# Attention values of two heads in column halves of one PSUM bank, with the softmax sums in a bank of their own

**Profile.** How to read it: one execution, slowest core, us unless ns; L and a number is a source line. 1 busy time by engine, 2 the same in 40 slices (tenths; PEclk the granted TensorE clock), 3 DMA queues, 4 the chain that set the end, 5 groups by cost and what they waited for, 6 DMA issues and landing times.

```text
span 711.7 us, 11715 instructions; the slowest of 8 cores (704.5 to 711.7 us)
## 1 busy us (share of the span) xinstructions
PE 620.0 (87%) x3162; PEld 247.7 (35%) x3224; DVE 343.7 (48%) x579; ACT 408.8 (57%) x529; POOL 243.8 (34%) x289
## 2 busy tenths in 40 slices
PE   3699879997689999999797999998899899859991
PEld 1256423333233333333332333333333333313440
DVE  2288811346443334365557252456663424772255
ACT  0165579863576675767464666675668586422211
POOL 4277530111121332313324143334333232354346
PEclk9999989999899999999998999999999999988996
DMA  8889476584235363446562764445675432335302
GB/s 138 136 126 139 62 85 110 91 160 58 66 48 101 62 105 45 75 61 114 95 123 57 131 107 63 61 66 97 151 230 81 62 66 54 63 131 121 56 2 118
DMA packets 41615, 66.15 MB, mean 93 GB/s; under 512 B 13776, under 2 KB 15952, under 8 KB 41296
## 3 DMA queue, kind: packets, MB, share of 16 engines
q0 software_dynamic: 21232, 38.31, 38.2%
q1 hardware_dynamic: 20320, 27.09, 12.9%
HBM read 95.04 MB, written 8.52 MB: 145 GB/s over the span
## 4 chain that ended last, share of the span: by engine, by line
PE 61%; DVE 11%; issue 9%; DMA 8%; ACT 8%; POOL 2%; DVEq 1%; SPq 0%; ACTq 0%; POOLq 0%
PE PS L256 60%; ACT PT L265 3%; DVE E L799 2%; DMA D<-E 2%; DMA SZ<-ws 2%; DMA R<-den 2%; DVE SS L388 2%; DVE WR L268 1%; ACT WR L265 1%; DMA XT<-xT 1%; DVE SZ L268 1%; POOL R L268 1%; POOL SM L268 1%; ACT G L265 1%; DVE G L271 1%
## 5 line engine op out<-in xcount | busy, mean ns | idle before, releaser
L265 ACT ACTIVATE PT<-PS 128x1024 bf16<-128x1024 f32 (+1 forms) x304 | 295.3, 1016 | 123.3 <-PE PS L256 122.6
L256 PE MATMUL PS<-XT,WROT 128*128 128x512 bf16 x873 | 223.9, 389 | 5.5 <-DVE G L271 3.3
L256 PE MATMUL PS<-PT,VX 128*128 128x512 bf16 (+3 forms) x669 | 162.0, 358 | 28.7 <-DVE E L799 18.8
L256 PEld LDWEIGHTS PS<-XT,WROT 128*128 128x128 bf16 x896 | 87.7, 100 | 111.8 <-issue 20.0
L268 POOL TENSOR_TENSOR T<-G 128x512 bf16<-128x512 f32 x32 | 42.6, 1332 | 153.6 <-DVE G L271 122.1
L256 PEld LDWEIGHTS PS<-PT,VX 128*128 128x128 bf16 x688 | 52.4, 98 | 123.0 <-issue 92.2
L271 DVE SCALAR_TENSOR_TENSOR G<-G,PS 128x512 f32<-128x512 f32 x64 | 43.3, 686 | 103.1 <-PE PS L256 96.0
L268 POOL TENSOR_TENSOR R<-R,SZ 128x512 f32<-128x512 f32 x32 | 38.1, 1192 | 148.2 <-DMA R<-den 145.3
L256 PE MATMUL PS<-QB,KB 64*128 64x512 bf16 x512 | 81.7, 386 | 6.7 <-ACT PT L265 4.4
L268 DVE TENSOR_TENSOR SZ<-E,R 64x512 bf16<-64x512 f32 x64 | 59.3, 927 | 52.9 <-POOL R L268 49.2
L265 ACT ACTIVATE G<-PS,CVH 128x512 f32<-128x512 f32 x64 | 44.1, 688 | 60.1 <-PE PS L256 55.2
(11 more groups left out here) (64 smaller groups left out, 399.0 us busy)
## 6 DMA issues: line engine op xcount, KB each, us to landing
WROT<-wg POOLq DMA_DIRECT2D x100, 256.0 KB, 6.0
R<-den SPq DMA_DIRECT2D x64, 128.0 KB, 3.9
T<-x SPq DMA_DIRECT2D x8, 512.0 KB, 5.7
out<-T SPq DMA_DIRECT2D x8, 512.0 KB, 3.3
QB<-x SPq DMA_DIRECT2D x6, 512.0 KB, 4.8
out<-QB SPq DMA_DIRECT2D x6, 512.0 KB, 3.2
SZ<-ws POOLq DMA_DIRECT2D x8, 256.0 KB, 8.1
XT<-xT POOLq DMA_DIRECT2D x2, 1024.0 KB, 10.6
```

The source lines that it names most:

```text
L256: s.op("pe", lambda e: e.matmul(out, lhsT=lhsT, rhs=rhs, start=start, stop=stop, skip_group_check=skip), reads=reads, writes=writes)
L265: s.op("act", lambda e: e.activation(out=out, in_=in_, func=func, **kw), reads=reads, writes=writes)
```

**Starting point.**

| what | value |
|---|---|
| time, median of 3 runs | 714.71 us (713.57 to 788.83) |
| profiled execution: its time, its span | 713.28 us, 711.7 us (slowest of 8 cores; the others from 704.5) |
| TensorE matmul busy | 620.0 us, 87% of the span, granted clock 0.965 on this core |
| ScalarE, VectorE, GpSimd busy | 408.8, 343.7, 243.8 us |
| VectorE, `E` copies from PSUM | 64, mean 681 ns, 41.0 us |
| VectorE, `SZ` from `E` and `R` | 64, mean 927 ns, 59.3 us |
| GpSimd, `R` times `SZ` | 32, mean 1192 ns, 38.1 us |
| GpSimd, `T` (`MT`) from two `G` | 32, mean 1332 ns, 42.6 us |
| chain that ended last | TensorE 61%, VectorE 11%, issue 9%, DMA 8%, ScalarE 8%, GpSimd 2% |

**Reference program.**

```python
h = x @ w_in
qa, ka, va, za, qb, kb, vb, zb, ga, gb = jnp.split(h, IN_OFFSETS, axis=-1)
ya = windowed_sink_attention(qa, ka, va, sink_a)      # softmax over |t-s| <= 128, with ALiBi, plus a sink in the sum
ya = (ya * jax.nn.silu(za)) @ w_proj_a
qh = axial_rope(rms_norm_heads(qb, qnorm_b), row_idx, col_idx)
kh = axial_rope(rms_norm_heads(kb, knorm_b), row_idx, col_idx)
yb = blockwise_global_attention(qh, kh, vb)           # softmax over all 2048 keys
yb = (yb * jax.nn.silu(zb)) @ w_proj_b
y = (sigmoid(ga + b_gate_a) * ya + sigmoid(gb + b_gate_b) * yb) @ w_out
out = layer_norm(DN_ALPHA * x + y, ln_g, ln_b)
```

**Patch.** The values of both heads of a pair go to the two 64-row halves of one bank (`XBK`), as two matmuls with 64 weight columns each; `VX` holds no ones any more. The sums are separate matmuls of 32 columns of ones into 32-row quarters of bank `YBK`, two heads times even and odd steps, issued for four steps at a time. The epilogue multiplies the value bank by the gate straight from PSUM on VectorE, ScalarE copies the sums, and the two partial sums are added in `rec`; the GpSimd gate step is gone. `PT` has 6 slots, `G` 5 buffers. `MT` is added on VectorE. The layer norm's scale, gain and bias are two VectorE operations per tile.

```diff
-        VX = sb("VX", [128, 16, 384], BF16)
+        VX = sb("VX", [128, 16, 256], BF16)
+        ONES = sb("ONES", [128, 32], BF16)
...
-        PT = sb("PT", [128, 4, 2, 512], BF16)
-        G = sb("G", [128, 3, 512], F32)
-        E = sb("E", [128, 3, 2, 512], F32)
-        R = sb("R", [128, 2, 512], F32)
-        D = sb("D", [128, 3, 8], F32)
+        PT = sb("PT", [128, 6, 2, 512], BF16)
+        G = sb("G", [128, 5, 512], F32)
+        O = sb("O", [128, 3, 512], F32)
+        R = sb("R", [128, 3, 512], F32)
+        D = sb("D", [128, 3, 2, 8], F32)
...
         def s_copy(t, bk):
-            vdst = VX[:, t, :].rearrange("p (g s d) -> p g s d", g=2, s=3)[:, :, 0:3:2, :]
-            vsrc = PS[:, bk + 1, 128:384].rearrange("p (g s d) -> p g s d", g=2, s=2)
-            act(vdst, vsrc, AF.Copy, pk(bk + 1), [("V", t)])
+            act(VX[:, t, :], PS[:, bk + 1, 128:384], AF.Copy, pk(bk + 1), [("V", t)])
...
-            return (g_rr[0] - 1) % 3
+            return (g_rr[0] - 1) % 5
...
                     if w == 1:
-                        tt("pool", MT[:, o, :], G[:, gs[0], :], G[:, gs[1], :], ALU.add,
+                        tt("dve", MT[:, o, :], G[:, gs[0], :], G[:, gs[1], :], ALU.add,
...
-                s.op("dve", lambda e: e.tensor_scalar_mul(out=SM[:, st, 1:2], in0=MV[:, st, 0:1], scalar1=-1.0),
-                     reads=[("MV", st)], writes=[("SM", st, 1)])
-                tt("pool", SM[:, st, 2:3], SM[:, st, 0:1], NHALF[:], ALU.pow, [("SM", st, 0), ("NHALF",)], [("SM", st, 2)])
-                tt("pool", SM[:, st, 3:4], SM[:, st, 1:2], SM[:, st, 2:3], ALU.mult, [("SM", st, 1), ("SM", st, 2)],
-                   [("SM", st, 3)])
+                tt("pool", SM[:, st, 1:2], SM[:, st, 0:1], NHALF[:], ALU.pow, [("SM", st, 0), ("NHALF",)], [("SM", st, 1)])
+                if t == 15:
+                    s.op("dve", lambda e: e.tensor_scalar(out=SM[:, st, 2:3], in0=MV[:, st, 0:1], scalar1=SM[:, st, 1:2],
+                                                          scalar2=-1.0, op0=ALU.mult, op1=ALU.mult),
+                         reads=[("MV", st), ("SM", st, 1)], writes=[("SM", st, 2)])
...
                     later(2, norm)
                 elif t < 15:
...
-            def scale(lo, hi):
+            def gain(lo, hi):
...
-                act(xb[:, sl], xb[:, sl], AF.Identity, ks + [("SM", st, 2), ("SM", st, 3), rg], ks,
-                    bias=SM[:, st, 3:4], scale=SM[:, st, 2:3])
+                stt(xb[:, sl], xb[:, sl], MV[:, st, 0:1], LNG[:, sl], ALU.subtract, ALU.mult,
+                    ks + [("MV", st), ("LNG",), rg], ks)
...
+            def back(lo, hi):
+                sl, ks = part(lo, hi)
+                stt(xb[:, sl], xb[:, sl], SM[:, st, 1:2], LNB[:, sl], ALU.mult, ALU.add,
+                    ks + [("SM", st, 1), ("LNB",), rg], ks)
             def affine(eng, tab, key, op, lo, hi):
...
             def norm():
                 if t < 15:
-                    scale(0, 2)
-                    later(1, gain)
+                    gain(0, 2)
+                    later(1, store)
                 else:
-                    scale(0, 1)
-                    scale(1, 2)
-                    affine("dve", LNG, ("LNG",), ALU.mult, 0, 1)
-                    affine("pool", LNG, ("LNG",), ALU.mult, 1, 2)
-                    affine("dve", LNB, ("LNB",), ALU.add, 0, 1)
+                    gain(0, 1)
+                    sl, ks = part(1, 2)
+                    act(xb[:, sl], xb[:, sl], AF.Identity, ks + [("SM", st, 1), ("SM", st, 2), rg], ks,
+                        bias=SM[:, st, 2:3], scale=SM[:, st, 1:2])
+                    back(0, 1)
                     send(0, 1)
+                    affine("dve", LNG, ("LNG",), ALU.mult, 1, 2)
...
                     send(1, 2)
-            def gain():
-                affine("pool", LNG, ("LNG",), ALU.mult, 0, 2)
-                later(2, back)
...
-            def back():
-                if t < 12:
-                    affine("dve", LNB, ("LNB",), ALU.add, 0, 2)
-                    later(1, store)
-                else:
-                    affine("dve", LNB, ("LNB",), ALU.add, 0, 1)
-                    affine("pool", LNB, ("LNB",), ALU.add, 1, 2)
-                    store()
...
             def store():
+                back(0, 2)
                 send(0, 2)
...
-                self.slot = k % 4
+                self.slot = k % 6
...
-            def pv(self, h):
-                vb = 0 if self.kind == "A" else 192
-                first = True
-                for j, a, b in self.parts:
-                    lh = VX[:, j, vb + 64 * h:vb + 64 * h + 128]
-                    if self.kind == "B":
-                        sta, sto = self.idx == 0, self.last
-                    else:
-                        sta, sto = self.idx == 0 and first, True
-                    mm(PS[:, XBK + h, a:b], lh, PT[:, self.slot, h, a:b], sta, sto,
-                       [("V", j), ("VX1", 0), ("VX1", 1), ("PT", self.slot)], pk(XBK + h), skip=self.kind == "A")
-                    first = False
+            def pv(self):
+                vb = 0 if self.kind == "A" else 128
+                for n_, (j, a, b) in enumerate(self.parts):
+                    for h in range(2):
+                        rows = slice(64 * h, 64 * h + 64)
+                        if self.kind == "B":
+                            sta, sto = self.idx == 0, self.last
+                        else:
+                            sta, sto = self.idx == 0 and n_ == 0, True
+                        mm(PS[rows, XBK, a:b], VX[:, j, vb + 64 * h:vb + 64 * h + 64], PT[:, self.slot, h, a:b], sta, sto,
+                           [("V", j), ("PT", self.slot)], pk(XBK, h), skip=True)
...
+            def ones(self):
+                lo, hi = self.lo, self.hi
+                for h in range(2):
+                    q = 2 * h + self.idx % 2
+                    mm(PS[32 * q:32 * q + 32, YBK, lo:hi], ONES[:], PT[:, self.slot, h, lo:hi], self.idx < 2, True,
+                       [("ONES",), ("PT", self.slot)], pk(YBK, h), skip=True)
         def epilogue(kind, c, Q):
-            k, kr = it_n[0] % 3, it_n[0] % 2
+            k = it_n[0] % 3
             it_n[0] += 1
...
             sz, zk = SZ[:, Q % 2, ch, :], ("SZ", ch, Q % 2)
-            for h in range(2):
-                s.op("dve", (lambda h: lambda e: e.tensor_copy(out=E[:, k, h, :], in_=PS[:, XBK + h, :]))(h),
-                     reads=pk(XBK + h), writes=[("E", k, h)])
-            for h in range(2):
-                dma("sp", D[64 * h:64 * h + 64, k, :],
-                    E[64 - 64 * h:65 - 64 * h, k, h, :].rearrange("o (p c) -> o p c", c=8), [("E", k, h)], [("D", k, h)])
+            tt("dve", O[:, k, :], PS[:, XBK, :], sz, ALU.mult, pk(XBK) + [zk, RG_SZ], [("O", k)])
+            act(R[:, k, :], PS[:, YBK, :], AF.Copy, pk(YBK), [("R", k, 0), ("R", k, 1)])
+            for i_ in range(2):
+                dma("sp", D[:, k, i_, :], R[32 * i_:32 * i_ + 65:64, k, :].rearrange("h (p c) -> h p c", c=8),
+                    [("R", k, 0), ("R", k, 1)], [("D", k, i_)])
             def rec():
...
-                if kind == "A":
-                    s.op("dve", lambda e: e.tensor_scalar(out=D[:, k, :], in0=D[:, k, :], scalar1=ESINK[:, c:c + 1],
-                                                          scalar2=None, op0=ALU.add), reads=kd + [("ESINK",)], writes=kd)
-                s.op("dve", lambda e: e.reciprocal(out=D[:, k, :], in_=D[:, k, :]), reads=kd, writes=kd)
-                dma("sp", d_den[k].rearrange("(p c) -> p c", c=8), D[:, k, :], kd, [("DEN", k)])
+                d0, d1 = D[:, k, 0, :], D[:, k, 1, :]
+                stt(d0, d0, ESINK[:, c:c + 1] if kind == "A" else 0.0, d1, ALU.add, ALU.add, kd + [("ESINK",)], kd)
+                s.op("dve", lambda e: e.reciprocal(out=d0, in_=d0), reads=kd, writes=kd)
+                dma("sp", d_den[k].rearrange("(p c) -> p c", c=8), d0, kd, [("DEN", k)])
             def spread():
...
-                    dma("sp", R[64 * h:64 * h + 64, kr, :],
-                        d_den[k][512 * h:512 * h + 512].unsqueeze(0).to_broadcast([64, 512]), [("DEN", k)], [("R", kr, h)])
...
-            def gate():
-                tt("pool", R[:, kr, :], R[:, kr, :], sz, ALU.mult, [("R", kr, 0), ("R", kr, 1), zk, RG_SZ],
-                   [("R", kr, 0), ("R", kr, 1)])
+                    dma("sp", R[64 * h:64 * h + 64, k, :],
+                        d_den[k][512 * h:512 * h + 512].unsqueeze(0).to_broadcast([64, 512]), [("DEN", k)], [("R", k, h)])
             def final():
-                for h in range(2):
-                    rows = slice(64 * h, 64 * h + 64)
-                    tt("dve", sz[rows], E[rows, k, h, :], R[rows, kr, :], ALU.mult,
-                       [("E", k, h), ("R", kr, h), RG_SZ], [zk])
+                tt("dve", sz, O[:, k, :], R[:, k, :], ALU.mult, [("O", k), ("R", k, 0), ("R", k, 1), RG_SZ], [zk])
                 final_done.add((ch, Q))
             later(3, rec)
```

(15 more changed lines are left out.)

**Predicted.** TensorE was taken to bound the attention stage (busy 433 of 472 us). About -2 us for matmuls, -8 for epilogue waits and -4 in the last stretch gave 715 - 14 = 701 us, range 684 to 722.

**Outcome.** Change in run time: -2.9%.

The changed kernel takes 691.67 us (median of 4 runs, 690.76 to 694.05) beside 714.14 us for the kernel before on the same chip: ratio 0.9711, 95% interval 0.9657 to 0.9764, that is 20.6 us less. The ratio leaves out a disturbed run that the median of before contains, so the two medians lie a little further apart than it says. The profiled execution took 690.76 us, its slowest core a span of 688.5 us.

What follows compares the result with a forecast made beforehand.

Steps and rivals of the forecast that it cites:

- Matmul part: TensorE's attention matmuls: fewer value passes against added ones and changes of shape, nearly a wash, about -2 us.
- The fear that they would not overlap: Strongest opposing case: value column halves run one after another, 110 us more, about 825 us; slower by over 2% had 0.14.
- One gating operation in place of two copies, no GpSimd step, and half the final operations should give back about half: -8 us: Attention epilogue: about half of TensorE's 17.9 us of waits for the two PSUM copies comes back, -8 us.
- held 43.7 us by GpSimd's gating: Attention epilogue: VectorE's 43.7 us held by GpSimd's gating, cited beside TensorE's copy waits in the -8 us term.
- Five gate buffers and the addition on VectorE give about -4 there: Last stretch, TensorE busy 55 of 80 us: more gate buffers and VectorE's addition save about 4 us.

**Why the forecast was right in direction and too small.**

The main cause, outright: TensorE waited for VectorE at the ends of the attention items, and the change makes VectorE free the value bank sooner. In the attention stage TensorE's waits that the profile puts down to another engine fell from 41.4 to 24.2 us, those at the epilogue's reads of PSUM from 18.8 to 9.2. With fewer long stalls the granted clock of the slowest core rose from 0.965 to 0.977, at most about 6 us in that stage. That stage gave 21.7 us of the profiled 23.2; the run-to-run ratio is 0.971, 20.6 us.

The other kernels bear this out, for the length of the stage goes with these waits (us, each from the slowest core of the profiled execution):

| kernel | TensorE's waits for other engines | attention stage |
|---|---|---|
| the whole change | 24.2 | 504.0 |
| the change, gating put back on GpSimd | 24.1 | 504.0 |
| old layer norm, `MT` sum and gate buffers put back | 26.2 | 509.1 |
| kernel before, GpSimd's large operations moved to VectorE | 35.4 | 517.9 |
| kernel before, only values and sums changed | 36.8 | 522.3 |
| kernel before | 41.4 | 525.7 |
| the change, only values and sums put back | 44.2 | 526.4 |
| kernel before, only the epilogue changed | 46.7 | 538.2 |

In the last row the stage is longer by more than its waits; why stays open.

Two things made VectorE late, and the runs price them in part. First, GpSimd's large operations beside VectorE: a 0.69 us VectorE operation with two SBUF inputs that ran beside a layer-norm multiplication on GpSimd ended about 0.54 us after it, so that it took 2.03 us, and a pair of such steps 5.50 us. With only GpSimd's layer norm, `MT` sum and gating moved to VectorE, banks and copies left as they were, the kernel took 700.8 us, 1.8% less than before, and no step was stretched. Second, the release itself: two copies out of two banks. With one read of the value bank, and the sums in a bank that ScalarE copies, the changed kernel is another 8 to 9 us lower, at 691.7. That all of this is the release is not shown: the step also has two more gate buffers and two more `PT` slots, and the kernel it is compared with loses 6.5 us of TensorE's time behind VectorE's waits for the reciprocals' transfer, at the gating step moved there. No kernel had the new banks and a freed GpSimd with two copies. The parts do not add up singly: values and sums changed alone gave 711.9 us and the new epilogue alone 726.2; with GpSimd's layer norm but without its gating, the changed kernel took 697.0 us; with its gating but without its layer norm, 692.6.

Point by point:

- Matmul part (fewer value passes, one pass of ones, more changes of shape) a wash, about -2 us: right. With values and ones alone changed, the kernel took 711.9 us, ratio 0.998. Column halves run side by side (four passes in 0.55 us), and the extra changes of shape, about 0.12 us each, take most of it back. The fear that they would not overlap, at 825 us, did not come true.
- "One gating operation in place of two copies, no GpSimd step, and half the final operations should give back about half: -8 us": right in that TensorE's waits at the copies halved (18.8 to 9.2 us), but the means were not all right and the size was too small. The epilogue named there does not do it by itself: on the old banks it made the kernel 14 us slower, and GpSimd's gating step put back cost nothing. The forecast also counted the copies alone: the waits at the masks (5.5 to 3.8), at the final step (4.3 to 0.8) and at the gates (4.5 to 2.4) fell too, and the clock behind the stalls was left out. The attention stage gave 21.7 us where about 10 were forecast.
- VectorE "held 43.7 us by GpSimd's gating" as a reason: wrong as a price. With the gating back on GpSimd in the changed kernel VectorE waited 26.2 us for it, and the kernel took 692.6 us, as without. In the kernel before part of such a wait did reach TensorE (2.57 us of VectorE's idle time ahead of a stall of 3.85 us); how much in all was not measured. What else held VectorE on the path was the stretching of its own operations, their number, and transfers that it waited for in its queue.
- "Five gate buffers and the addition on VectorE give about -4 there": too much for the last stretch, which fell from 71.0 to 69.5 us. Gate buffers had cost nothing in it before: behind its first matmul TensorE did not wait there until the output projection. The time behind TensorE's last matmul fell from 16.0 to 11.7 us with the new layer norm, but the output projection now waits for VectorE five times, 4.0 us in all, where it had waited 0.8 us for GpSimd. With layer norm, `MT` and gate buffers put back the kernel took 697.0 us, so they are worth 5 us, most of it in the attention stage (509.1 us there with them put back, 504.0 with them). That -4 comes close to these 5 us is luck: the forecast had them in another place.
- Not foreseen: values and epilogue need each other. The new epilogue on the old banks took 726.2 us, slower than before; ScalarE waited 29.6 us for VectorE at banks that both read, which explains a part of it. So the forecast's total, 701 us, came near with terms that do not hold singly, and that is luck too. Giving values and sums a bank each is, by these waits, what the matmul part is good for here; its passes are not.

**What to carry to other kernels.**

Price a change of tile shape along with the passes it saves: here one and a half changes of about 0.12 us per batch used up most of the one pass in four that was saved. At the end of an accumulation, count what stands in its engine's queue ahead of the read that frees the bank, and keep two engines from reading the same bank if the scheduler makes one wait for the other and one of them feeds TensorE. Look also for operations in that queue that wait for a transfer: all work behind them waits with them. An engine's long wait for another is no cost until it reaches the engine that sets the time: putting one back, as was done with the gating, takes one run and tells.

**What the runs showed of the hardware.**

VectorE operations with two SBUF inputs were drawn out to about 0.54 us past the end of the large GpSimd operation beside them: 345.51 against 344.97 us above, and the same 0.54 for the pair of final steps in the timeline of the kernel before:

```profile
377.94 5.50 DVE L268 TENSOR_TENSOR SZ<-E,R 64x512 bf16<-64x512 f32 x2 [3.54 <-POOL R L268]
...
377.80 2.35 POOL L268 TENSOR_TENSOR QB<-QB,LNG 128x1024 f32<-128x1024 f32 x1
380.11 2.79 POOL L268 TENSOR_TENSOR T<-T,LNG 128x1024 f32<-128x1024 f32 x1
```

The pair ends at 383.44 us, the second multiplication on GpSimd at 382.90. In the attention stage of that kernel eleven such 0.69 us steps were drawn out, each to 0.54 or 0.55 us past a layer-norm multiplication or an `MT` sum on GpSimd; a step that takes 1.23 us alone ended 1.08 us past one. What is left behind GpSimd's end is thus a little less than the step alone takes. Beside GpSimd's one-column operations (about 0.94 us) the steps kept their 0.69 us. Copies from PSUM, with no SBUF input, kept to 639 to 693 ns in that kernel. The Trainium skill states the conflict in SBUF — State Buffer, Who interferes with whom: "A DVE instruction with two SBUF inputs contends with a GpSimd instruction that reads SBUF". The trace agrees, and with GpSimd emptied the longest final step fell from 2753 to 690 ns.

The cores of the changed kernel lie further apart than before: 674.2 to 688.5 us, where it was 704.5 to 711.7. The slowest has one stall of 3.8 us that TensorE spends on VectorE, which had itself waited 6.1 us for the sums' transfer to land, while core 5 waits 3.9 us for `O` in all and has a mean clock of 0.991. The four longest cores, 684.4 to 688.5 us, all have a stall of 3.8 to 5.4 us for `O` between 511 and 520 us, behind VectorE's waits of 6.1 to 7.7 us for that transfer; the other four, up to 681.5 us, have no wait for `O` above 1.6. The metric is the slowest core, so part of the gain still depends on when a transfer lands.
